# Gathers that add into their destination, and an opening with three transpose bank pairs and its first weight tile in quarters

## The chip, the cores and the metric

One Trainium2 chip, one core. The number is device time in microseconds (us) of one execution of the whole program; every run of it does the same work. The engines are named as in the profile: PE (TensorE, matmul), PEld (its weight loads), DVE (VectorE), ACT (ScalarE), POOL (GpSimd) and SP (SyncE, which here only issues DMAs).

## What is computed

One inference step of a one-layer encoder over 544 tokens (512 of a prompt, 32 of a sample), model width 1024, all in float32. Cut to what matters here:

```python
def trunk_layer(x, p, s0, k_past, v_past, lam_init):
    h = rms_norm(x, p['norm_mix'])
    z = h @ p['w_in']                      # the opening of the kernel
    ...                                    # GLA branch, differential attention
    x = x + mix @ p['w_out']
    x = x + hmoe(rms_norm(x, p['norm_ffn']), ...)

def hmoe(h, ...):
    ...                                    # top-1 of 4 groups, then top-2 of its 4 experts
    y = jnp.zeros((T + 1, D), jnp.float32).at[slot_tok].add(yb * slot_w[:, None])
    return y[:T]

y = rms_norm(x, norm_final)                # the end of the kernel
```

Each token takes the weighted outputs of two of 16 experts. Their sum, added to x, goes through the last norm.

## The kernel before

Every engine has its own hand-written program; semaphores alone order them. Tokens lie in five row tiles (`TILES`): four of 128 rows and one of 32. Matrix products are made precise by splitting each operand into a high part (rounded by ACT, `fp32r`) and a low part (the rest, made by DVE), and adding three products (`three_products`, lines 1080 to 1082).

**The opening.** ACT issues the five loads of x (line 741), then makes each tile's square sum and root (`root`, lines 756 and 757). DVE scales the tile (`scale_x`, lines 1488 and 1489). PE transposes it, eight 128x128 pieces into two PSUM banks (line 1066). ACT copies the high part out (`turned_hi`, line 763), DVE the low part (`turned_lo`, line 1494). The pairs are banks 4 and 5 and banks 6 and 7 in turn, so the transposes of tile i wait until the low part of tile i-2 is out (`s_hT`). Meanwhile the first weight tile, 1024x256 values in the buffer `ring`, is split: `take_apart(0)` is one ACT instruction of 2048 columns per partition (line 750) and one of DVE (line 1499). SP issues the load of that tile after the third tile of x has landed (`s_x[2]`, line 493), then those of two more weight tiles and eleven small parameter loads; the load of weight tile 3 stands behind them in SP's program (line 503). PE works on units: a unit is 24 matmuls of 272 columns into one of three banks (u % 3), and a weight tile of the first projection has four. Units 0 and 1 need tiles 0 to 2 of x turned, units 2 and 3 all five. Unit u waits until unit u-3 has been copied out by ACT (line 927) or DVE (line 1767). In ACT's program the split of weight tile 1 stands ahead of the copy of unit 0.

**The experts.** 16 blocks of 128 slots, each with six parts of weights of 1 MB (`raw`, loaded by SP). ACT rounds a part (line 952), DVE makes its low part (line 1896). ACT scales the output of an expert and stores it to the DRAM buffer `y_rows` (line 988). The outputs of the last two experts are not stored: they stay on the core as `y_hi` and `y_lo`, and PE adds them into each token tile through one-hot matmuls (`own_rows`, line 1453).

**The end.** The tokens whose rows come from earlier experts fetch them from `y_rows` by indirect DMAs on POOL (`rows_out`, line 683). There are two rounds k = 0 and 1, of five gathers each, one per row tile. Round 0 reads blocks 0 to 12 and waits for the store of block 12 and for a part of expert 14 (`s_part`, line 687), since its buffers `yg` lie over weight buffers. Round 1 reads blocks 0 to 13. What is fetched is then added to `x2` (the residual rows in SBUF): eight of the ten additions run on POOL (`add_rows`, line 698), two on DVE (line 1961). DVE's program has the two additions between `low_of(0)`, the low part of `y_lo` of expert 14, and the two halves of `y_lo` of expert 15 (line 1964). After them, for each row tile: DVE adds the two PSUM banks of `own_rows` to `x2` (line 2014), ACT makes the square sum and the root (lines 1058 and 1059), DVE multiplies by the root and `gfin` (`finish`, line 2005), and SP stores the tile (line 564).

## Time and profile before

| | us |
|---|---|
| median of 3 runs (lowest to highest) | 1083.39 (1082.74 to 1087.63) |
| the profiled execution | 1086.62 |
| its span from the first to the last instruction | 1084.9 |
| first product matmul starts | 24.38 |
| last expert matmul starts | 1056.52 |
| last DVE instruction starts | 1081.25 |
| PE busy in the span | 1011.6 (93%) |
| DVE, ACT, POOL busy | 636.9 (59%), 522.3 (48%), 97.6 (9%) |

A start time is counted from the start of the span. A row of a time-ordered view reads: start, duration, engine, line, operation, output <- inputs, shapes, count, and in brackets the idle time of that engine just before it with what ended it. Durations of successive matmuls overlap: the distance from start to start is the throughput.

### The profile page before, as it was taken

The numbers are of one execution on the slowest core, as the hardware profiler recorded it, in microseconds if no ns is written. First come the engines' busy times: TensorE is split into PE (matmuls) and PEld (weight loads), VectorE is DVE, ScalarE is ACT, GpSimd is POOL, SyncE is SP. The second block draws the span as 40 slices with busy tenths as digits, with TensorE's granted clock in tenths as the row PEclk, the third lists the DMA queues.
The fourth block names the chain that finished last, engine by engine and source line by source line (L and its number), as shares of the span: only waits on it lengthen the run. The fifth ranks groups of instructions, "written<-read, shape, count | busy, mean of one in ns | idle before, by whom it ended". The sixth has DMA issues, their size and how long they took to land.

```text
span 1084.9 us, 17299 instructions
## 1 busy us (share of the span) xinstructions
PE 1011.6 (93%) x7164; PEld 914.2 (84%) x7164; DVE 636.9 (59%) x910; ACT 522.3 (48%) x696; POOL 97.6 (9%) x113
## 2 busy tenths in 40 slices
PE   4999999999999989999999989993799999999994
PEld 3999999989998879888998889992588888888872
DVE  5223944332225664556442456327798888898987
ACT  5225633222224444554344523125478878787872
POOL 1200000000000000000010020000000101010167
PEclk9999999999999998999999999996799999999997
DMA  8873562556567153121874242718599999999963
GB/s 205 230 98 49 69 97 51 59 98 80 115 112 171 39 66 52 40 78 40 214 136 144 92 160 93 257 40 306 191 382 398 401 397 401 395 402 395 380 230 116
DMA packets 110646, 197.44 MB, mean 182 GB/s; under 512 B 10462, under 2 KB 55518, under 8 KB 110576
## 3 DMA queue, kind: packets, MB, share of 16 engines
q1 hardware_dynamic: 100032, 158.28, 52.4%
q0 software_dynamic: 7904, 28.58, 7.1%
q10 hardware_dynamic: 2640, 9.57, 2.2%
q8 instruction: 52, 0.85, 0.3%
q14 instruction: 18, 0.15, 0.0%
HBM read 174.92 MB, written 21.50 MB: 181 GB/s over the span
## 4 chain that ended last, share of the span: by engine, by line
PE 76%; DVE 11%; ACT 5%; issue 4%; DMA 2%; POOL 2%; ACTq 0%; DVEq 0%; POOLq 0%
PE ps L1080 22%; PE ps L1082 21%; PE ps L1081 21%; PE ps L1066 4%; PE ps L1258 1%; POOL yg L683 1%; ACT w_hi L750 1%; PE ps L1242 1%; PE ps L1212 1%; PE ps L1227 1%; DVE w_lo L1499 1%; DMA ring<-in_w_in_dram 1%; DVE prob L1686 1%; DVE lo L1896 1%; PE ps L1226 1%
## 5 line engine op out<-in xcount | busy, mean ns | idle before, releaser
L1896 DVE TENSOR_TENSOR lo<-raw,e_hi 128x2048 fp32r<-128x2048 f32 x96 | 220.0, 2300 | 34.3 <-ACT e_hi L952 34.3
L952 ACT ACTIVATE e_hi<-raw 128x2048 fp32r<-128x2048 f32 x96 | 184.0, 1918 | 60.2 <-PE ps L1082 48.7
L1080 PE MATMUL ps<-h_hi,w_hi 128*128 128x272 f32 x640 | 190.9, 298 | 1.3 <-DVE w_lo L1499 1.1
L1082 PE MATMUL ps<-h_hi,w_lo 128*128 128x272 f32 x640 | 186.3, 291 | 0.0
L1081 PE MATMUL ps<-h_lo,w_hi 128*128 128x272 f32 x640 | 185.8, 290 | 0.0
L1499 DVE TENSOR_TENSOR w_lo<-ring,w_hi 128x2048 fp32r<-128x2048 f32 x44 | 100.8, 2291 | 91.1 <-ACT w_hi L750 91.1
L1080 PEld LDWEIGHTS ps<-h_hi,w_hi 128*128 128x128 f32 x640 | 122.2, 191 | 9.1 <-issue 7.2
L1081 PEld LDWEIGHTS ps<-h_lo,w_hi 128*128 128x128 f32 x640 | 122.3, 191 | 0.2
L1082 PEld LDWEIGHTS ps<-h_hi,w_lo 128*128 128x128 f32 x640 | 121.9, 191 | 0.0
L750 ACT ACTIVATE w_hi<-ring 128x2048 fp32r<-128x2048 f32 x44 | 84.0, 1908 | 71.1 <-DMA ring<-in_w_in_dram 30.5
L1080 PE MATMUL ps<-e_hi,x_hi 128*128 128x512 f32 x264 | 106.9, 405 | 4.6 <-DVE x_lo L1901 3.8
L1080 PE MATMUL ps<-w_hi,h_hi 128*128 128x256 f32 x384 | 109.0, 284 | 0.0
L1081 PE MATMUL ps<-w_lo,h_hi 128*128 128x256 f32 x384 | 108.5, 283 | 0.0
L1082 PE MATMUL ps<-w_hi,h_lo 128*128 128x256 f32 x384 | 107.6, 280 | 0.0
L1082 PE MATMUL ps<-e_hi,x_lo 128*128 128x512 f32 x264 | 103.8, 393 | 0.0
L1081 PE MATMUL ps<-lo,x_hi 128*128 128x512 f32 x264 | 103.5, 392 | 0.0
L1080 PEld LDWEIGHTS ps<-w_hi,h_hi 128*128 128x128 f32 x384 | 72.2, 188 | 2.2 <-issue 1.6
L1082 PEld LDWEIGHTS ps<-w_hi,h_lo 128*128 128x128 f32 x384 | 72.7, 189 | 0.0
L1081 PEld LDWEIGHTS ps<-w_lo,h_hi 128*128 128x128 f32 x384 | 72.1, 188 | 0.0
L901 ACT ACTIVATE prob<-prob,att_m 128x128 f32<-128x128 f32 (+3 forms) x64 | 35.5, 555 | 67.0 <-DVE att_m L1686 67.0
L1080 PEld LDWEIGHTS ps<-e_hi,x_hi 128*128 128x128 f32 x264 | 50.0, 189 | 15.2 <-DVE x_lo L1901 4.2
L1082 PEld LDWEIGHTS ps<-e_hi,x_lo 128*128 128x128 f32 x264 | 50.0, 189 | 11.2
(418 smaller groups left out, 1985.3 us busy)
## 6 DMA issues: line engine op xcount, KB each, us to landing
ring<-in_w_in_dram SPq DMA_DIRECT2D x32, 1024.0 KB, 10.1
raw<-in_w_gate_dram SPq DMA_DIRECT2D x32, 1024.0 KB, 12.6
raw<-in_w_up_dram SPq DMA_DIRECT2D x32, 1024.0 KB, 11.8
raw<-in_w_down_dram SPq DMA_DIRECT2D x32, 1024.0 KB, 13.5
y_rows<-yo ACTq DMA_DIRECT2D x14, 512.0 KB, 6.9
y_rows<-att POOLq DMA_DIRECT2D x8, 512.0 KB, 7.7
ring<-in_w_proj_a_dram SPq DMA_DIRECT2D x4, 1024.0 KB, 5.0
kraw<-in_cache_k_dram SPq DMA_DIRECT2D x4, 1024.0 KB, 9.6
```

Source lines behind the costliest of these rows:

```text
L683: pool.indirect_dma_start(got[k][i][0:n], None, src, bass.IndirectOffsetOnAxis(idx[0:n, k, i:i + 1], 0)).then_inc(s_yg[i], 16)
L750: act.activation(w_hi[:, n % 2], tile_ring(n), ACT.Copy).then_inc(s_hi, 1)
L901: last = act.activation(p[:, a, 0:w], p[:, a, 0:w], ACT.Exp, bias=att_m[:, k % 2, a:a + 1], scale=-1.0, accum_out=att_s[:, a, k:k + 1])
L952: act.activation(e_hi[:, buf], raw_of(slot), ACT.Copy).then_inc(s_ehi, 1)
L1066: last = pe.transpose(out, src, ident[0:ident_n, 0:ident_n])
L1080: pe.matmul(out, left[0], right[0], start=first, stop=False)
L1081: pe.matmul(out, left[0], right[1], start=False, stop=False)
L1082: return pe.matmul(out, left[1], right[0], start=False, stop=final)
L1212: last = pe.matmul(ps[:, 3 + 4 * (h // 2), DV * (h % 2):DV * (h % 2) + DV], kend[0:n, i, h], va[0:n, i, DV * h:DV * h + DV], start=True, s ...
L1226: pe.matmul(out, fmA[:, h, t0:t0 + n], state, start=True, stop=False)
L1499: dve.tensor_tensor(w_lo[:, n % RING], tile_ring(n), w_hi[:, n % 2].bitcast(F32), ALU.subtract).then_inc(s_lo, 1)
L1896: dve.tensor_tensor(lo_of(slot), raw_of(slot), e_hi[:, buf].bitcast(F32), ALU.subtract).then_inc(s_elo, 1)
```

## The change

It has two independent parts.

**The opening.** The transposes use three pairs of banks (`turn_bank`: 4, 6, 2, 4, 6), so tile i waits for the low part of tile i-3. The first weight tile is split in four quarters of 512 columns (two of the eight 128-row slices each) on ACT and on DVE, and unit 0 waits for each quarter only where it needs it. The square sum and scaling of the last row tile (32 rows) move behind the high and low parts of tiles 0 to 2; on DVE behind the split of the first weight tile too. Its transposes move behind unit 0 on PE. SP issues the first weight load after x tile 1, not 2, has landed.

**The end.** The gathers write `x2` itself with `compute_op=add`, so the DMA adds. The ten `tensor_tensor` additions on POOL and DVE, the buffers `yg` and the semaphores `s_early` and `s_late` are gone. So is the wait on `s_part`. Round 1 waits, per row tile, for the landing of round 0. The DVE addition at the end waits for both gathers of its row tile.

```diff
-            b = 4 + 2 * (i % 2)
+            b = turn_bank[i]                      # turn_bank = (4, 6, 2, 4, 6)
...
-            sp.wait_ge(s_x[2], 16)
+            sp.wait_ge(s_x[1], 16)
...
-            def rows_out(k, i, idx, src):
+            def rows_added(k, i, idx, src):
                 n = TILES[i][1]
-                pool.indirect_dma_start(got[k][i][0:n], None, src,
-                                        bass.IndirectOffsetOnAxis(idx[0:n, k, i:i + 1], 0)).then_inc(s_yg[i], 16)
+                pool.indirect_dma_start(x2[0:n, i], None, src, bass.IndirectOffsetOnAxis(idx[0:n, k, i:i + 1], 0),
+                                        compute_op=ALU.add).then_inc(s_yg[i], 16)
             pool.wait_ge(s_ovi, 1)
-            pool.wait_ge(s_part, part_of(NE - 2, 3, 0)[0] + 1)
-            pool.wait_ge(s_yst, 16 * (NE - 3))
...
+            for k in range(2):
+                pool.wait_ge(s_yst, 16 * (NE - 3 + k))
+                for i in range(NTILE):
+                    if k:
+                        pool.wait_ge(s_yg[i], 16)
+                    rows_added(k, i, ysl, y_rows[0:1 + CAP * (NE - 3 + k)])
...
-                act.activation(w_hi[:, n % 2], tile_ring(n), ACT.Copy).then_inc(s_hi, 1)
+                for q in range(FIRST) if n == 0 else (None,):
+                    cols = slice(0, KC * WC) if q is None else quarter(q)
+                    act.activation(w_hi[:, n % 2, cols], tile_ring(n)[:, cols], ACT.Copy).then_inc(s_hi, 1)
...
-            for i in range(NTILE):
+            for i in range(NTILE - 1):
                 root(i)
-                if 2 <= i < 4:
-                    turned_hi(i - 2)
+            for i in range(3):
+                turned_hi(i)
+            root(NTILE - 1)
             take_apart(0)
-            for i in range(2, NTILE):
+            for i in range(3, NTILE):
                 turned_hi(i)
...
+            def turn_rows(i):
+                n, b = TILES[i][1], turn_bank[i]
                 pe.wait_ge(s_h, i + 1)
-                if i >= 2:
-                    pe.wait_ge(s_hT, i - 1)
+                if i >= 3:
+                    pe.wait_ge(s_hT, i - 2)
...
+                        if u == 0 and c % (KC // FIRST) == 0:
+                            pe.wait_ge(s_lo, c // (KC // FIRST) + 1)
...
+                if u == 0:
+                    turn_rows(NTILE - 1)
...
-            for i in range(NTILE):
+            for i in range(NTILE - 1):
                 scale_x(i)
-                if 2 <= i < 4:
-                    turned_lo(i - 2)
-            turned_lo(2)
+            for i in range(3):
+                turned_lo(i)
             take_apart(0)
+            scale_x(NTILE - 1)
...
-            for i in range(2):
-                dve.wait_ge(s_yg[i], 32)
-                dve.wait_ge(s_early, i + 1)
-                add_rows(1, i)
...
-                if i < 2:
-                    dve.wait_ge(s_late, i + 1)
-                else:
-                    dve.wait_ge(s_early, 2 * i)
+                dve.wait_ge(s_yg[i], 32)
```

The order on the engines, at the three places that matter. First ACT in the opening, from the third square sum to the second weight tile (`sq` and `stat` are the square sum, `h_hi` the high part of the turned rows, `w_hi` that of a weight tile). Before:

```order
L756 ACTIVATE sq_75,stat<-x_77 128x1024
L757 ACTIVATE stat<-stat,eps 128x1
L763 ACTIVATE h_hi<-ps 128x8x128
L756 ACTIVATE sq_75,stat<-x_77 128x1024
L757 ACTIVATE stat<-stat,eps 128x1
L763 ACTIVATE h_hi<-ps 128x8x128
L756 ACTIVATE sq_75,stat<-x_77 32x1024
L757 ACTIVATE stat<-stat,eps 32x1
L750 ACTIVATE w_hi<-ring 128x2048
L763 ACTIVATE h_hi<-ps 128x8x128 x2
L763 ACTIVATE h_hi<-ps 128x8x32
L750 ACTIVATE w_hi<-ring 128x2048
```

and with the change, from the fourth square sum:

```order
L741 ACTIVATE sq_75,stat<-x_77 128x1024
L742 ACTIVATE stat<-stat,eps 128x1
L748 ACTIVATE h_hi<-ps 128x8x128 x3
L741 ACTIVATE sq_75,stat<-x_77 32x1024
L742 ACTIVATE stat<-stat,eps 32x1
L735 ACTIVATE w_hi<-ring 128x512 x4
L748 ACTIVATE h_hi<-ps 128x8x128
L748 ACTIVATE h_hi<-ps 128x8x32
L735 ACTIVATE w_hi<-ring 128x2048
L913 ACTIVATE fmA<-ps 128x272 x2
```

The high part of row tile 2 has moved ahead of the first weight tile, which is in quarters.

Second DVE in the opening, from the third scaling on (`h_lo` and `w_lo` are low parts). Before:

```order
L1489 SCALAR_TENSOR_TENSOR x_77<-x_77,stat,gmix 128x1024
L1494 TENSOR_TENSOR h_lo<-ps,h_hi 128x8x128
L1488 RECIPROCAL stat<-stat 128x1
L1489 SCALAR_TENSOR_TENSOR x_77<-x_77,stat,gmix 128x1024
L1494 TENSOR_TENSOR h_lo<-ps,h_hi 128x8x128
L1488 RECIPROCAL stat<-stat 32x1
L1489 SCALAR_TENSOR_TENSOR x_77<-x_77,stat,gmix 32x1024
L1494 TENSOR_TENSOR h_lo<-ps,h_hi 128x8x128
L1499 TENSOR_TENSOR w_lo<-ring,w_hi 128x2048
L1494 TENSOR_TENSOR h_lo<-ps,h_hi 128x8x128
L1494 TENSOR_TENSOR h_lo<-ps,h_hi 128x8x32
```

and with the change:

```order
L1483 SCALAR_TENSOR_TENSOR x_77<-x_77,stat,gmix 128x1024
L1482 RECIPROCAL stat<-stat 128x1
L1483 SCALAR_TENSOR_TENSOR x_77<-x_77,stat,gmix 128x1024
L1488 TENSOR_TENSOR h_lo<-ps,h_hi 128x8x128 x3
L1495 TENSOR_TENSOR w_lo<-ring,w_hi 128x512 x4
L1482 RECIPROCAL stat<-stat 32x1
L1483 SCALAR_TENSOR_TENSOR x_77<-x_77,stat,gmix 32x1024
L1488 TENSOR_TENSOR h_lo<-ps,h_hi 128x8x128
L1488 TENSOR_TENSOR h_lo<-ps,h_hi 128x8x32
```

The scaling of the 32-row tile has moved behind the weight tile.

Third POOL at the end of the program, behind the last gather of expert inputs (`yg`, `yo` and `xg` are buffers for fetched rows, `x_127` is `x2`, `ysl` the row numbers). Before:

```order
L683 DMA yg<-y_rows,ysl 128x1024 x4
L683 DMA yg<-y_rows,ysl 32x1024
L698 TENSOR_TENSOR x_127<-yg,x_127 128x1024
L683 DMA yg<-y_rows,ysl 128x1024 x3
L683 DMA yo<-y_rows,ysl 128x1024
L683 DMA xg<-y_rows,ysl 32x1024
L698 TENSOR_TENSOR x_127<-yg,x_127 128x1024 x4
L698 TENSOR_TENSOR x_127<-yo,x_127 128x1024
L698 TENSOR_TENSOR x_127<-yg,x_127 32x1024
L698 TENSOR_TENSOR x_127<-xg,x_127 32x1024
```

and with the change:

```order
L684 DMA x_127<-y_rows,ysl 128x1024 x4
L684 DMA x_127<-y_rows,ysl 32x1024
L684 DMA x_127<-y_rows,ysl 128x1024 x4
L684 DMA x_127<-y_rows,ysl 32x1024
L695 TENSOR_LOAD ovi
```

POOL has only the ten gathers left.

## Rows read from the trace of the kernel before

**Rows 1.** The page, busy time of each engine and its share of the span.

```profile
PE 1011.6 (93%) x7164; PEld 914.2 (84%) x7164; DVE 636.9 (59%) x910; ACT 522.3 (48%) x696; POOL 97.6 (9%) x113
```

**Rows 2.** Chain that ended the opening, in order of time: start, duration, what.

```profile
9.11 8.91 DMA ring<-in_w_in_dram
...
24.38 0.59 PE ps L1080
```

**Rows 3.** Instructions in order of time, ACT, opening.

```profile
7.84 1.04 ACT L756 ACTIVATE sq<-x 128x1024 f32<-128x1024 f32 x1
...
9.21 1.04 ACT L756 ACTIVATE sq<-x 128x1024 f32<-128x1024 f32 x1
...
27.23 1.91 ACT L750 ACTIVATE w_hi<-ring 128x2048 fp32r<-128x2048 f32 x1 [3.51 <-DMA ring<-in_w_in_dram]
29.42 0.40 ACT L927 ACTIVATE fmA<-ps 128x272 f32<-128x272 f32 x1 [0.28 <-PE ps L1082]
...
52.35 1.92 ACT L750 ACTIVATE w_hi<-ring 128x2048 fp32r<-128x2048 f32 x1 [4.46 <-DMA ring<-in_w_in_dram]
```

**Rows 4.** Instructions in order of time, PE, opening.

```profile
9.67 3.65 PE L1066 MATMUL ps<-ident,x 128*128 128x128 f32 x16 [9.67 <-DVE x L1489]
...
16.84 1.94 PE L1066 MATMUL ps<-ident,x 128*128 128x128 f32 x8 [0.82 <-DVE h_lo L1494]
22.27 1.03 PE L1066 MATMUL ps<-ident,x 32*128 32x32 f32 x8 [3.50 <-DVE h_lo L1494]
...
28.17 0.34 PE L1081 MATMUL ps<-h_lo,w_hi 128*128 128x272 f32 x1
...
29.23 0.28 PE L1080 MATMUL ps<-h_hi,w_hi 128*128 128x272 f32 x1
...
38.26 0.29 PE L1080 MATMUL ps<-h_hi,w_hi 128*128 128x272 f32 x1
```

**Rows 5.** Instructions in order of time, DVE, end.

```profile
1046.92 3.59 DVE L1896 TENSOR_TENSOR lo<-raw,e_hi 128x2048 fp32r<-128x2048 f32 x1 [0.22 <-ACT e_hi L952]
1050.43 0.68 DVE L1915 TENSOR_TENSOR x_lo<-ps,x_hi 128x512 fp32r<-128x512 f32 x1
1051.04 2.27 DVE L1896 TENSOR_TENSOR lo<-raw,e_hi 128x2048 fp32r<-128x2048 f32 x1
...
1060.26 3.30 DVE L1961 TENSOR_TENSOR x<-yg,x 128x1024 f32<-128x1024 f32 x1 [3.25 <-POOL x L698]
...
1065.71 2.36 DVE L2014 TENSOR_TENSOR x<-ps,x 128x1024 f32<-128x1024 f32 x2 [0.82 <-PE ps L1453]
...
1078.32 1.21 DVE L2014 TENSOR_TENSOR x<-ps,x 32x1024 f32<-32x1024 f32 x1
```

**Rows 6.** Line 2005 over the run: durations in ns, minimum, median, maximum.

```profile
L2005 DVE SCALAR_TENSOR_TENSOR x<-x,stat,gfin x5: 1273/2045/3137, 1068.7 to 1081.3; 128x1024 f32<-128x1024 f32 x4, 32x1024 f32<-32x1024 f32 x1
```

**Rows 7.** Instructions in order of time, POOL, end.

```profile
1045.85 2.51 POOL L698 TENSOR_TENSOR x<-yg,x 128x1024 f32<-128x1024 f32 x1 [6.53 <-DMA yg<-y_rows,ysl]
1048.51 2.85 POOL L683 DMA_INDIRECT yg<-y_rows,ysl  x1 [0.15 <-issue]
...
1057.80 10.39 POOL L698 TENSOR_TENSOR x<-yg,x 128x1024 f32<-128x1024 f32 x4
```

**Rows 8.** Instructions in order of time, PE, end.

```profile
1051.17 0.50 PE L1080 MATMUL ps<-e_hi,x_hi 128*128 128x512 f32 x1 [0.74 <-DVE x_lo L1915]
...
1059.54 0.79 PE L1453 MATMUL ps<-y_hi,oh 128*128 128x512 f32 x1 [2.63 <-issue]
...
1064.28 0.50 PE L1453 MATMUL ps<-y_hi,oh 128*128 128x512 f32 x1 [0.35 <-DVE y_lo L1964]
```

**Rows 9.** Store of block 13 (issued 1036.20) and gather of 1035.72, to landing.

```profile
DMA to landing us min/median/max: 8.5/9.1/9.8
```

**Rows 10.** The last two weight loads, issued at 1030.3 and 1033.1, to landing.

```profile
DMA to landing us min/median/max: 6.2/8.1/10.0
```

**Rows 11.** Instructions in order of time, ACT, end: first use of those weights.

```profile
1044.98 1.91 ACT L952 ACTIVATE e_hi<-raw 128x2048 fp32r<-128x2048 f32 x1
```

More of the change, by code:

```diff
@@ L46 @@
 RING, AHEAD = 3, 2
+FIRST = 4
 NSTEP, LAG = 4 * DH, 3
@@ L215, in build @@
         y_hi, y_lo, sqf = lay(W, H, ("y_hi", [P, 2, D], F32R), ("y_lo", [P, 2, D], F32R), ("sqf", [P, D], F32))
-        yg = at(H, "yg", [P, 8, D])
-        got = [[yg[:, i] for i in range(NTILE)], [yg[:, 5], yg[:, 6], yg[:, 7], yo[:], xg[:]]]
         own_bank = (0, 2, 6, 4, 0)
@@ L316, in build @@
         s_yhi, s_ylo = sem("s_yhi"), sem("s_ylo")
-        s_cmb, s_early, s_late = sem("s_cmb"), sem("s_early"), sem("s_late")
+        s_cmb = sem("s_cmb")
         s_yg = [sem(f"s_yg{i}") for i in range(NTILE)]
@@ L436, in emptied, with quarter @@
             eng.wait_ge(s_ev[units[u]["eng"]], units[u]["count"])
+        turn_bank = (4, 6, 2, 4, 6)
+        def quarter(q):
+            return slice(KC * WC // FIRST * q, KC * WC // FIRST * (q + 1))
         def turned(i):
-            b = 4 + 2 * (i % 2)
+            b = turn_bank[i]
             return ps[:, b:b + 2].rearrange("p b (c t) -> p (b c) t", t=P)[:, :, 0:TILES[i][1]]
@@ L722, in more_rows @@
                     if i == 0:
-                        for t in range(NTILE):
-                            for k in range(2):
-                                rows_out(k, t, yso, y_rows)
+                        for k in range(2):
+                            for t in range(NTILE):
+                                pool.wait_ge(s_yg[t], 32 + 16 * k)
+                                rows_added(k, t, yso, y_rows)
             more_rows(0)
@@ L763, in turned_hi @@
                 act.activation(h_hi[:, :, t0:t0 + n], turned(i), ACT.Copy).then_inc(s_h0, 1)
-            for i in range(NTILE):
+            for i in range(NTILE - 1):
                 root(i)
-                if 2 <= i < 4:
-                    turned_hi(i - 2)
+            for i in range(3):
+                turned_hi(i)
+            root(NTILE - 1)
             take_apart(0)
-            for i in range(2, NTILE):
+            for i in range(3, NTILE):
                 turned_hi(i)
@@ L1283, in _ @@
                 if d["first"]:
-                    pe.wait_ge(s_lo, n + 1)
+                    if n:
+                        pe.wait_ge(s_lo, n + FIRST)
                     if kind == "wo" and d["nth"] == 0:
@@ L1496, in take_apart @@
             def take_apart(n):
-                dve.wait_ge(s_hi, n + 1)
-                dve.tensor_tensor(w_lo[:, n % RING], tile_ring(n), w_hi[:, n % 2].bitcast(F32), ALU.subtract).then_inc(s_lo, 1)
+                for q in range(FIRST) if n == 0 else (None,):
+                    cols = slice(0, KC * WC) if q is None else quarter(q)
+                    dve.wait_ge(s_hi, n + FIRST if q is None else q + 1)
+                    dve.tensor_tensor(w_lo[:, n % RING, cols], tile_ring(n)[:, cols], w_hi[:, n % 2, cols].bitcast(F32),
+                                      ALU.subtract).then_inc(s_lo, 1)
             dve.wait_ge(s_wr, 16)
-            for i in range(NTILE):
+            for i in range(NTILE - 1):
                 scale_x(i)
-                if 2 <= i < 4:
-                    turned_lo(i - 2)
-            turned_lo(2)
+            for i in range(3):
+                turned_lo(i)
             take_apart(0)
+            scale_x(NTILE - 1)
             for i in range(3, NTILE):
@@ L1990, in more_blocks @@
                     if i == 0:
-                        dve.wait_ge(s_early, 8)
-                        dve.wait_ge(s_late, 2)
                         for t in range(NTILE):
                             dve.wait_ge(s_yg[t], 64)
-                            for k in range(2):
-                                add_rows(k, t)
-                                dve.wait_ge(s_late, 2 + 2 * t + k + 1)
             more_blocks(0)
```

27 lines of the change are left out of this document (1 added, 26 removed).

## Prediction, made before the changed kernel ran

> **What bounds the kernel now.** I read the page first. PE is busy for 93% of the span, so DVE, ACT or POOL can gain only where PE stands still [rows 1]. The time-ordered views show two such stretches, the first 24 us and the last 28 us, and the change touches just these.
>
> In the opening the chain runs through the load of the first weight tile, issued at 9.11 and landed at 18.02, and its split, to the first product matmul at 24.38 [rows 2]. From there PE runs without a gap: unit 1 starts at 29.23 and unit 4 at 38.26, so a unit takes 3.01 us [rows 4]. Unit 0 took 4.85, since its first 16 matmuls ran at half speed: the first matmul that is clearly shorter is that of 28.17.
>
> At the end there are three losses. POOL's addition at 1045.85 [rows 7] lies over a DVE subtraction that took 3.59 us where its equal took 2.27 [rows 5]; the small subtraction behind it came late, and PE stood 0.74 us [rows 8]. Then DVE waited for POOL until 1060.26 and needed 3.30 us for one addition [rows 5], and PE waited for the `y_lo` behind it [rows 8]. Last, POOL's additions run on from 1057.80 beside DVE's multiplications of line 2005, which took 1.27 us at best and 3.14 at worst [rows 6, 7]. Line 2014, which reads PSUM and one SBUF tile, kept its 1.21 us next to the same additions [rows 5].
>
> **Opening, step by step.** SP now issues when x tile 1 is there. ACT took tile 1 at 7.84 without idle time [rows 3], so the load starts at least 1.27 us sooner than at 9.11. With the same 8.91 us it lands at 16.75; if it only queues behind the remaining x loads, at 18.02 as before.
>
> ACT has a square sum and root every 1.37 us (7.84 to 9.21) [rows 3]; four of them, with a little waiting for tile 3, end at about 12.2. PE turns tiles 0 and 1 in 3.65 us from 9.67 and needs 1.9 for tile 2 [rows 4], which with a third pair of banks follows at once: done at 15.2. The high part of tile 2 costs about 1.0 (1024 columns, like the square sum), to 16.25; the root of the last tile 1.4, to 17.65. The first quarter then costs between 0.48 (a fourth of 1.91) and 0.68 (what DVE takes for 512 columns) [rows 3, 5], to 18.2, and DVE's quarter 0.68, to 18.9. So unit 0 starts at 18.95, with the weight load no longer the last thing. If the load lands at 18.02, it starts at 19.3.
>
> The other quarters come every 0.6 to 0.7 us and PE needs 1.36 cold for the six matmuls of one, so they are hidden; that the split costs 0.2 to 0.4 more in pieces lies beside PE. Unit 0 ends at 23.8. The transposes of the last tile, formerly in PE's idle time, now stand on the path: 1.03 us cold, half of that warm; I take 0.7 since the clock has risen by then. The scaling they need follows DVE's fourth quarter, 21.0 to 22.3. Unit 1 starts at 24.5 against 29.23: **4.7 us**, with 4.3 and 5.2 for the ends named.
>
> What is late next? (1) ACT splits weight tile 1, landed at 27.23, before it copies unit 0: 27.23 + 1.91 + 0.40 = 29.5, and unit 3 wants that bank at 24.5 + 6.0 = 30.5. Slack 1.0. (2) DVE's low part and its copy of unit 1 end at 29.2 + 2.3 + 0.4 = 31.9; unit 4 starts at 33.5. Slack 1.6. (3) Weight tile 3 stands behind SP's eleven small loads and landed at 52.35 [rows 3]; split by 56.6. Its first unit is eleven after unit 1: 29.23 + 33.1 = 62.3 before, 57.6 now. Slack 1.0. All three hold even if those loads gain nothing from the earlier start. POOL's zero fill of `y_rows` still waits for the last turned tile, which moves little.
>
> A rule and the row: from 9.67 to 18.78 PE did nothing but transposes (32 of them), and the last eight still took 1.94 us, as slow as the first [rows 4]; the product matmuls were faster 3.8 us after their start. TensorE: Matmul & The Clock Gate of the Trainium skill (Part 4, PE-mode transpose) says that transposes don't count as activity for the clock. By this unit 0 stays cold and the 4.7 stands; were it wrong, the denser transposes (9.67 to 17.1 without a gap) would have raised the clock.
>
> **End, step by step.** Times are those of before; the shift by the opening comes on top.
> (a) No addition on POOL at 1045.85: the subtraction takes 2.27 instead of 3.59, its successor ends before PE's earlier part does, and the 0.74 us gap goes with the slow first matmul behind it: 0.9.
> (b) PE's 2.63 us of "issue" before 1059.54 stays: it lies after the last expert matmul, where PE's program jumps over the overflow code. But `y_lo` of expert 15 no longer waits behind the second addition. Twelve matmuls (1059.54 to about 1063.8) are followed at once by four (0.95 us and 0.15 to the result): 64.9 instead of 65.71, 0.8.
> (c) Line 2005 runs five times, 1.27 each without POOL: the profile has 3.14 at most, 2.05 in the middle and 1.27 at least [rows 6]; in order they are 3.14, 2.05, 2.04, 1.28 and 1.27. Saved: 1.87 + 0.78 + 0.77 = 3.4. Nothing else becomes late: ACT's square sum and root take about 1.5 us behind each addition and stay one tile ahead.
> Sum: **5.1 us**.
>
> The gathers remain. A plain one took 2.85 us on POOL and 9.8 to landing under load [rows 7, 9]. Round 1 starts when block 13 is stored, 1036.20 + 8.5 = 1044.7 [rows 9], instead of 1048.51. No row shows an adding DMA. Lower bound for its extra cost: nothing, as the same rows move. Upper bound: the DMA reads its destination too, so twice the traffic, 20 us to landing instead of 9.8. The first tile's is needed at 64.0: it lands at 54.5 by the lower bound and 64.7 by the upper, a loss of 0.7. The last one is issued by about 1058.7 (five at 2.8) and needed at 1078.32 less the 4.2 us won by then, 1074: it lands by 1068.5, or 1078.7, a loss of 4.7. I take the lower end, since the last weights had landed by 1040.3 [rows 10] and round 1 has the queues to itself. Round 0 is hidden: it starts up to 3 us sooner.
>
> **Sum.** 4.7 + 5.1 = 9.8 us. Of the profiled execution (1086.62, of which 1084.9 is span) 1076.8 is left; that execution was 3.2 above the median of the runs, so of 1083.39 it is **1073.6**.
>
> **Rivals.**
> *Adding gathers land late.* Up to 4.7 of the 5.1 is lost: 1078.3; half of it, 1076. For it: all adds are reads of x2 and writes back, and round 1 waits tile by tile for round 0. Against: 9 us of slack for the first.
> *The weights stream late in the opening.* One of the three slacks of 1.0, 1.6 and 1.0 is gone, since earlier loads of x, weights and the zero fill collide: a 2 to 3 us stall in units 3, 4 or 12. 1076 to 1077. This is also the case in which the change doesn't do what it says: PE starts early and waits later.
> *The clock rises on transposes.* Unit 0 takes 3.0, 1.8 less; but ACT's copy at 29.5 then comes 0.9 after unit 3 wants it: 0.9 more in all, 1072.7.
> *Slower: adding DMAs are so slow that the tail waits.* The two rounds move 4.3 MB from about 1026 on. At R MB per us the last tile is ready at 1026 + 4.3/R. It costs nothing until 1074, and the whole change turns into a loss past 1078.3 + 4.7 = 1083: R below 0.075 MB per us (75 GB/s; the store of block 13, 0.5 MB, took 8.5 us with everything around it, 62 GB/s for one of several streams [rows 9]). At 60 GB/s: 1097.7 instead of 1083, 1083.4 + 14.7 = 1098. There is a second bite: round 0 shares the queues with the last two weight loads. The one issued at 1030.3 landed at 1040.3 and ACT took it at 1044.98 [rows 10, 11], so past 4.7 us of delay PE waits as well.
>
> **How the numbers follow.** Forecast 0.60 (own range 1071 to 1076), late gathers 0.13, late weights 0.12, clock 0.07, slower 0.06, the rest unnamed noise. The slow case and the last few per cent are left out: 1070.5 to 1079. A measurement can tell 0.5% (5.4 us) from no change, so faster means below 1078.0: forecast, clock, nearly all of late weights and two thirds of late gathers, 0.85; within 0.5%: 0.09; slower 0.06.
>
> **What would show it.** Right: first product matmul near 19.0 and 16 cold ones; unit 1 at 24.5; no idle of PE before units 3, 4, 12; no gap before the last expert's second half; all of line 2005 at 1.27; first line-2014 addition released by PE and not by a DMA. Wrong: idle on PE behind weight tile 3, DVE waiting for a DMA into x2, the PE gap of 2.63 grown, or POOL taking much more than 2.9 us for a gather.

## The result, and the profile after

The changed kernel takes 1082.05 us in the median of 15 runs (1078.18 to 1084.00), against 1086.88 for the kernel before beside it. The ratio is 0.9958 (0.9945 to 0.9972). That is a gain of 4.6 us, where 9.8 were forecast, and the time lies above the range. Of the 8.5 us between 1073.6 and 1082.05, 3.5 come from the base: the forecast was counted from the median of 3 runs (1083.39), and 15 runs of the kernel before have 1086.88. The gain, 4.6 for 9.8, is what the account below is about. The span of the profiled execution went from 1084.9 to 1080.9.

| start of (us) | before | after | earlier by |
|---|---|---|---|
| first product matmul | 24.38 | 17.98 | 6.40 |
| unit 1 | 29.23 | 23.26 | 5.97 |
| split of weight tile 6 on ACT | 104.25 | 101.33 | 2.92 |
| split of weight tile 24 on ACT | 389.44 | 386.51 | 2.93 |
| last Silu on ACT | 1044.48 | 1041.78 | 2.70 |
| last expert matmul | 1056.52 | 1053.82 | 2.70 |
| first placing matmul (`own_rows`) | 1059.54 | 1058.77 | 0.77 |
| first addition of DVE from PSUM | 1065.71 | 1065.14 | 0.57 |
| last DVE instruction | 1081.25 | 1077.29 | 3.96 |

The table already names the two losses: 3 us between unit 1 and tile 6, and 2 us between the last expert matmul and the first placing matmul. The views show what stands there. The page answers to [rows 1]: POOL has lost its additions, PE is as busy as before.

```profile
PE 1009.1 (93%) x7164; PEld 913.0 (84%) x7164; DVE 628.0 (58%) x911; ACT 522.5 (48%) x699; POOL 79.6 (7%) x105
```

PE in order of time, opening (answers to [rows 4]). Unit 11 starts at 55.08, unit 12 at 59.36:

```profile
9.81 4.20 PE L1052 MATMUL ps<-ident,x 128*128 128x128 f32 x24 [9.81 <-DVE x L1483]
15.12 1.07 PE L1052 MATMUL ps<-ident,x 128*128 128x128 f32 x8 [1.11 <-DVE h_lo L1488]
17.98 0.36 PE L1069 MATMUL ps<-h_hi,w_hi 128*128 128x272 f32 x1 [1.79 <-DVE w_lo L1495]
...
23.26 0.39 PE L1069 MATMUL ps<-h_hi,w_hi 128*128 128x272 f32 x1
...
55.08 0.40 PE L1069 MATMUL ps<-h_hi,w_hi 128*128 128x272 f32 x1 [1.44 <-ACT fmA L913]
...
59.36 0.36 PE L1069 MATMUL ps<-h_hi,w_hi 128*128 128x272 f32 x1 [0.99 <-DVE fmA L1764]
```

The last two rows are idle time that before did not exist. PE waits for copies of units (`fmA`), not for weights. ACT's rows say why the copy is late (answers to [rows 3]):

```profile
26.18 1.92 ACT L735 ACTIVATE w_hi<-ring 128x2048 fp32r<-128x2048 f32 x1 [2.43 <-DMA ring<-in_w_in_dram]
28.00 0.38 ACT L913 ACTIVATE fmA<-ps 128x272 f32<-128x272 f32 x1
...
52.83 1.91 ACT L735 ACTIVATE w_hi<-ring 128x2048 fp32r<-128x2048 f32 x1 [10.80 <-DMA ring<-in_w_in_dram]
54.65 0.38 ACT L913 ACTIVATE fmA<-ps 128x272 f32<-128x272 f32 x1
```

ACT stood 10.80 us at the split of weight tile 3, and the copy of unit 8 stands behind that split in its program. DVE waits for ACT's split in the same way and copies unit 9 late. The load of tile 3 is the last row of SP's queue here, issued at the same moment as before (40.70):

```profile
27.33 8.87 SPq L460 DMA_DIRECT2D small<-in_gla_norm_dram  x4
...
40.73 18.04 SPq L507 DMA_DIRECT2D ring<-in_w_in_dram  x3
```

The end, PE in order of time (answers to [rows 8]), then ACT (answers to [rows 11]), then DVE (answers to [rows 5]), then the last two weight loads, issued at 1027.6 and 1030.4, to landing (answers to [rows 10]), then the line of `finish` over the run (answers to [rows 6]):

```profile
1051.19 0.50 PE L1069 MATMUL ps<-e_hi,x_hi 128*128 128x512 f32 x1 [0.74 <-DVE lo L1893]
...
1053.82 0.39 PE L1071 MATMUL ps<-e_hi,x_lo 128*128 128x512 f32 x1
1058.77 0.79 PE L1447 MATMUL ps<-y_hi,oh 128*128 128x512 f32 x1 [4.56 <-issue]
1059.36 0.63 PE L1447 MATMUL ps<-y_lo,oh 128*128 128x512 f32 x1
...
1064.02 0.39 PE L1447 MATMUL ps<-y_hi,oh 128*128 128x512 f32 x1
```

```profile
1046.90 1.91 ACT L938 ACTIVATE e_hi<-raw 128x2048 fp32r<-128x2048 f32 x1 [1.31 <-DMA raw<-in_w_down_dram]
```

```profile
1065.14 2.35 DVE L1995 TENSOR_TENSOR x<-ps,x 128x1024 f32<-128x1024 f32 x2 [9.43 <-PE ps L1447]
...
1077.29 1.27 DVE L1989 SCALAR_TENSOR_TENSOR x<-x,stat,gfin 32x1024 f32<-32x1024 f32 x1
```

```profile
DMA to landing us min/median/max: 12.0/14.3/16.5
```

```profile
L1989 DVE SCALAR_TENSOR_TENSOR x<-x,stat,gfin x5: 1271/1283/1285, 1068.1 to 1077.3; 128x1024 f32<-128x1024 f32 x4, 32x1024 f32<-32x1024 f32 x1
```

`finish` is at 1.28 us all five times, as forecast. But the last weight part landed 16.5 us after its issue, ACT waited 1.31 us for it, and PE's pause after the last expert matmul grew from 2.63 to 4.56 us. [Rows 10] give two loads together. Taken singly, the load issued at 1030.3 took 6.2 us in the kernel before, and the last one, issued at 1033.1, took:

```profile
DMA to landing us min/median/max: 10.0/10.0/10.0
```

So the last load landed 6.5 us later than before, counted from its issue.

### The profile page after: what moved, and what is told of

Read it like the earlier page. It is cut to its first block, busy times and chain, and to the rows that moved or that the text cites. A ratio compares the mean times of both kernels' runs of the same rounds, so it can differ in the third digit from the quotient of the medians.

```text
span 1080.9 us, 17287 instructions
## 1 busy us (share of the span) xinstructions
PE 1009.1 (93%) x7164; PEld 913.0 (84%) x7164; DVE 628.0 (58%) x911; ACT 522.5 (48%) x699; POOL 79.6 (7%) x105
## 4 chain that ended last, share of the span: by engine, by line
PE 74%; DVE 11%; ACT 5%; issue 4%; DMA 3%; SPq 3%; ACTq 0%; DVEq 0%
PE ps L1069 21%; PE ps L1071 20%; PE ps L1070 20%; PE ps L1052 4%; DMA raw<-in_w_down_dram 2%; PE ps L1247 1%; ACT w_hi L735 1%; PE ps L1231 1%; DMA ring<-in_w_in_dram 1%; DVE lo L1893 1%; PE ps L1201 1%; PE ps L1216 1%; DVE w_lo L1495 1%; DVE prob L1683 1%; SPq L460 1%
## 5 line engine op out<-in xcount | busy, mean ns | idle before, releaser
L1495 DVE TENSOR_TENSOR w_lo<-ring,w_hi 128x2048 fp32r<-128x2048 f32 (+1 forms) x47 | 101.0, 2155 | 97.1 <-ACT w_hi L735 96.9
L735 ACT ACTIVATE w_hi<-ring 128x2048 fp32r<-128x2048 f32 (+1 forms) x47 | 84.2, 1798 | 72.2 <-DMA ring<-in_w_in_dram 32.6
```

Of the source, the lines that this page charges most:

```text
L735: act.activation(w_hi[:, n % 2, cols], tile_ring(n)[:, cols], ACT.Copy).then_inc(s_hi, 1)
L1495: dve.tensor_tensor(w_lo[:, n % RING, cols], tile_ring(n)[:, cols], w_hi[:, n % 2, cols].bitcast(F32), ALU.subtract).then_inc(s_lo, 1)
```

## The experiments

Two questions: where do the 3 us of the opening go, and why is the pause at the end longer? My theory for the first was SP's order (small loads ahead of weight tile 3); for the second, that the adding gathers slow other DMAs, the fetch of PE's instructions among them. To tell the parts apart without the scatter of whole runs, each profile gives three numbers: by how much the split of weight tile 24 (389 us) starts earlier than before, the same for the last Silu, and the stretch from the last Silu to the last DVE instruction.

| kernel | median (range) | ratio, 95% interval | tile 24 | Silu | stretch |
|---|---|---|---|---|---|
| before | 1086.88 (1082.51 to 1088.51) | | 0 | 0 | 36.77 |
| after | 1082.05 (1078.18 to 1084.00) | 0.9958 (0.9945 to 0.9972) | 2.93 | 2.70 | 35.51 |
| 1 opening alone | 1082.43 (1080.18 to 1085.41) | 0.9980 (0.9966 to 0.9994) | 2.38 | 6.45 | 36.79 |
| 2 end alone | 1085.53 (1077.35 to 1087.26) | 0.9981 (0.9959 to 1.0003) | -0.01 | 0.21 | 36.46 |
| 3 small loads on POOL | 1080.26 (1076.09 to 1083.87) | 0.9946 (0.9927 to 0.9965) | 2.25 | 4.80 | 33.36 |
| 4 gathers without add | 1078.39 (1076.38 to 1082.50) | 0.9940 (0.9918 to 0.9962) | 2.69 | 5.26 | 31.79 |
| 5 no second round | 1076.49 (1073.90 to 1080.73) | 0.9894 (0.9873 to 0.9916) | 2.51 | -0.95 | 29.95 |
| 6 twelve matmuls ahead of the jump | 1077.43 (1075.23 to 1081.13) | 0.9918 (0.9895 to 0.9941) | 1.57 | 4.27 | 29.66 |
| 7 late first round | 1078.51 (1077.35 to 1079.78) | 0.9922 (0.9901 to 0.9942) | 0.81 | 2.94 | 30.46 |
| 8 small loads behind tile 3 | 1079.14 (1077.35 to 1085.23) | 0.9930 (0.9906 to 0.9954) | 4.31 | 4.72 | 35.98 |
| 9 = 6 + 8 | 1076.41 (1074.34 to 1077.65) | 0.9909 (0.9890 to 0.9928) | 3.60 | 5.61 | 32.23 |
| 10 = 6 + 7 + 8 | 1077.09 (1076.79 to 1078.90) | 0.9922 (0.9904 to 0.9941) | 0.94 | 3.44 | 30.37 |
| 11 copies ahead of the split | 1080.90 (1077.14 to 1083.19) | 0.9955 (0.9936 to 0.9974) | 0.56 | 2.57 | 35.80 |
| 12 before, with edit 6 | 1087.11 (1082.72 to 1091.02) | 1.0005 (0.9988 to 1.0022) | -0.56 | -0.85 | 36.91 |
| 13 zero writes late | 1079.86 (1075.71 to 1081.10) | 0.9928 (0.9902 to 0.9953) | 3.80 | 3.36 | 34.34 |
| 14 = 6 + 13 | 1072.99 (1070.99 to 1073.98) | 0.9876 (0.9852 to 0.9900) | 6.68 | 9.34 | 30.49 |
| 15 before, with edit 13 | 1086.63 (1082.29 to 1087.65) | 0.9993 (0.9977 to 1.0009) | 0.02 | -0.64 | 36.75 |

Each ratio is taken against runs of the kernel before that were made beside it; their medians were 1086.3 to 1087.3. Against the changed kernel only numbers 5, 6, 7, 9, 10 and 14 have intervals that lie apart from its own. What numbers 3, 4, 8, 11 and 13 say, they say by their traces.

### 1 and 2, each part alone

The first has only the edits to the opening, the second only those to the end.

> The opening of the changed kernel with the end of the kernel before. My theory: PE reaches unit 1 at about 23.3 to 24.5 us instead of 29.2, but 3.0 us are given back where units 11 and 12 wait for copies that stand behind the split of weight tile 3 on ACT and DVE; what is left is 2.9 us, 1084.0 against 1086.9, ratio 0.9973. Rival, that the opening is worth what was forecast (4.7) or what unit 1 shows (6.0) and the end eats the rest: 1081 to 1082, ratio 0.9945 to 0.9957.

> The end of the changed kernel with the opening of the kernel before. My theory: line 2005's partner takes 1.28 us five times (3.4 gained), but adding gathers occupy the DMA engines longer, so that the last weight load lands later than its use and PE's stop after the last expert matmul is longer than 2.63 us; 1.9 us are left, 1085.0, ratio 0.9983. Rival, that the end alone brings the forecast 5.1 us, since the collisions come only from PE being earlier: 1081.8, ratio 0.9953.

Each part alone gives about 0.2%, and together they give 0.42%. As far as intervals of 0.14% and 0.22% to either side can tell, they add. Neither interval reaches what was forecast for its part (4.7 and 5.1 us). With the opening alone PE has the same two gaps (1.16 and 1.00). With the end alone the pause is 5.90 us.

### 3 and 8, SP's small loads

Number 3 has POOL issue them, ahead of its wait on `s_mz`. Number 8 leaves them on SP:

```diff
-                if n == RING:
-                    small_loads()
...
+            small_loads()                         # with pool.dma_start in place of sp.dma_start
             pool.wait_ge(s_mz, 1)
```

```diff
-                if n == RING:
+                if n == RING + 1:
                     small_loads()
```

> The changed kernel with the eleven small parameter loads issued by POOL instead of SP, so that SP issues the load of weight tile 3 once tile 0 is used up. My theory: that load is issued at about 32.5 us instead of 40.7 and lands by 45, ACT no longer waits 10.8 us for it, units 11 and 12 don't stand, and 3.0 us more are gained than by the changed kernel: 1079, ratio to the kernel before 0.993. Rival, that the DMA engines and not SP's program hold that load back (zero fill, small descriptors): it lands near 50 whoever issues what, and the time stays at 1082 (ratio 0.9958) or gets worse.

> The changed kernel with SP's eleven small parameter loads issued after the load of weight tile 3 instead of ahead of it. Theory (half of what the opening gained is given back because weight tile 3's load is issued at 40.7 us, behind those loads, so that ACT's split of it holds up the copy of unit 8 and DVE's split the copies of unit 9): the load is issued near 33 us, ACT no longer waits at it, PE's two gaps near 55 and 59 us (1.44 and 0.99) are gone, and the time falls by 1.5 to 2.5 us, to 1079.5 to 1080.5. Rival (the gaps come from the two engines' own work, not from the landing): ACT's wait at tile 3 shrinks but the gaps stay, time near 1082. A second rival: the small loads become late instead, and the constants block at about 55 us waits.

On POOL they collide with the first weight tile: unit 1 starts at 26.88, but then no gap follows. Tile 3 landed at 50.6 and not by 45, as the rival had it, though its load was issued at 36.22. Behind tile 3 they give the largest start up to 389 us so far (4.31), but PE now stops at other places. It stops 1.47 us at 29.91 for a copy that stands behind the split of tile 1, whose load landed at 27.66. And it stops 0.67 us at 57.97, because DVE's constants block, ahead of a copy, now waits for the small loads themselves, which was the second rival:

```profile
55.99 0.23 DVE L1519 CUSTOM_DVE_ANT_0 lamt<-lamt 128x64 f32<-128x64 f32 x1 [3.92 <-DMA lamt<-in_lambda_k_dram]
```

So late loads are the cause, and SP's order only part of it.

### 11, the order on ACT and DVE

```diff
+                if held and d["eng"] == "A":            # the same with "D" on DVE
+                    take_apart(held.pop())
                 for what in hooks.get(u, []):
                     do(*what)
                 if d["last"] and d["tile"] + AHEAD < len(wtiles):
-                    take_apart(d["tile"] + AHEAD)
+                    if d["tile"] + AHEAD == 3:
+                        held.append(3)
+                    else:
+                        take_apart(d["tile"] + AHEAD)
```

> The changed kernel with only the order of ACT and DVE changed at one place: the split of weight tile 3 stands behind the copy of unit 8 on ACT and behind the copy of unit 9 on DVE, instead of ahead of them; SP's order and so the landing of tile 3 near 52 us are as in the changed kernel. Theory (the gaps of PE at 55 and 59 us come from copies that stand behind a split that waits for its load): both gaps (1.44 and 0.99) go, though the load is as late as before, and units from 389 us on run 4 to 5 us ahead of the kernel before instead of 2.93; ratio 0.993 to 0.995, 1.5 to 2.4 us under the changed kernel. Rival (PE lacks the split itself): the gaps stay or move to unit 12, the first that needs tile 3.

The two gaps went, and this one came (PE, in order of time):

```profile
60.25 0.60 PE L1075 MATMUL ps<-h_hi,w_hi 128*128 128x272 f32 x1 [2.65 <-DVE w_lo L1501]
```

This is unit 12, the first that needs tile 3. Mending the order alone is worth nothing: the tile itself is too late, and one pause of 2.65 us stands where 1.44 and 0.99 were. The rival was right. Most of the further loss at 389 us (0.56 left, for 2.93) is the clock: behind this pause fifteen matmuls ran at half rate, granted clock 0.54 from 60 to 63 us, which cost about 1.6 us. In the changed kernel it stayed at 1.00.

### 13 and 15, POOL's writes of zeros

What holds the loads? The DMA queues of the changed kernel between 28 and 40 us, columns: packets, MB, share of the 16 DMA engines:

```profile
q0 software_dynamic: 1134, 4.07, 86.4%
q1 hardware_dynamic: 2185, 0.16, 13.1%
```

q0 carries what POOL issues: eight writes of 0.5 MB of zeros to `y_rows`, which nobody reads before the end. SP's small loads (q1) crawl beside them. The edit, in the changed kernel (13) and in the kernel before (15):

```diff
-            pool.wait_ge(s_hT, NTILE)
+            pool.wait_ge(s_w[2], 32)              # weight tile 5 has landed
             pool.dma_start(y_rows[0:1]...
```

> The changed kernel with one wait exchanged: POOL's nine writes of zeros to y_rows wait for the landing of weight tile 5 instead of for the last split of h, so they run near 78 to 92 us instead of 25 to 40. Theory (these writes hold SP's small loads, and so the issue and the landing of weight tile 3): tile 3's load is issued before 36 us and lands before 48, ACT's wait at it is under 5 us, both PE gaps near 55 and 59 us are gone, and from tile 6 on the program runs 4.5 to 6 us ahead of the kernel before instead of 2.93; 2 to 3 us under the changed kernel, ratio 0.992 to 0.994. Rival (SP is held by its own small packets): the load is issued at 39 us or later as now, gaps and time as in the changed kernel. A second rival: the writes only move the collision to the loads of tiles 6 and 7.

> The kernel before with the same single wait exchanged: the writes of zeros held until weight tile 5 has landed. Theory: in the kernel before PE has no gap near 55 us, so an earlier tile 3 is worth nothing, ratio 0.999 to 1.001. Rival (the writes slow more than tile 3, such as the first product or the split of tile 1, which ACT waits 3.51 us for): unit 1 starts earlier than 29.2 us and the ratio is under 0.998.

In number 13 q1 alone is at work from 28 to 40 us, SP issues tile 3's load at 34.65, and ACT waits at the split for PE, no longer for the load:

```profile
q1 hardware_dynamic: 3402, 0.78, 41.7%
```

```profile
46.75 1.92 ACT L735 ACTIVATE w_hi<-ring 128x2048 fp32r<-128x2048 f32 x1 [2.67 <-PE ps L1071]
```

PE has no gap up to 100 us, and what unit 1 had won (29.23 to 25.31, 3.92) is still there at 389 us (3.80). That is less than the 4.5 to 6 expected, since unit 1 itself came late in this profile, at a cold clock. The kernel before gains nothing by the same edit: the writes cost it nothing because its slack covered them. By the traces this settles the opening; in the timed runs the 0.3% more than the changed kernel lies within the scatter.

### 4, 5, 7 and 6, the end

Number 4 (the gathers overwrite `x2`, so that the row fetched last stands there alone), 5 (round 0 only, so that the rows of the second round are left out) and 7 (the first round later):

```diff
-                                        compute_op=ALU.add).then_inc(s_yg[i], 16)
+                                        ).then_inc(s_yg[i], 16)
```

```diff
-                for i in range(NTILE):
-                    if k:
-                        pool.wait_ge(s_yg[i], 16)
+                for i in range(NTILE) if k == 0 else ():
                     rows_added(...
```

```diff
+            pool.wait_ge(s_raw[part_of(NE, 5, 0)[3]], part_of(NE, 5, 0)[4])
             for k in range(2):
```

Number 6, on PE (the overflow code, which uses the banks, repeats the loop):

```diff
+            pe.wait_ge(s_ylo, 1)
+            for i in range(3):
+                for b in range(2):
+                    own_rows(i, 0, b)
             pe.wait_ge(s_ovi, 1)
             n_ovf = pe.value_load(...
...
             more_blocks(0)
-            pe.wait_ge(s_ylo, 1)
-            for i in range(3):
-                for b in range(2):
-                    own_rows(i, 0, b)
```

> The changed kernel with gathers that overwrite x2 instead of adding to it; so the expert rows of earlier blocks and the residual are not summed, all else runs. My theory: a plain packet of 4 KB takes 0.17 us of a DMA engine against 0.31 for an adding one, so the last weight load lands before 1041 us, PE has no stop of 0.74 us there, and the stop behind the last expert matmul is back at 2.6 us from 4.56: 1.5 to 2.8 us less than the changed kernel, 1080, ratio 0.9935. Rival, that the longer stop has nothing to do with adding: the stop stays at 4.5 us and at most 0.8 us is gained, ratio 0.995.

> The changed kernel without the second round of adding gathers, so expert 14's rows are left out of the output. Theory (the adding gathers in flight slow what PE and ACT fetch at the end): only five adding gathers are left and they lie at 1023 to 1035 us, so the gap of PE ahead of the first placing matmul falls from 4.56 us to about 2.7, ACT's wait on the last weight part (1.31) falls little since that load is issued during the first round, and the time falls by 2 to 3.5 us against the changed kernel, to 1078.5 to 1080. Rival (the gap has to do with the phase of the run, not with gathers): the gap stays at 4 us or more and the time within 1 us of 1082. What the sum of rows cost at the end is untouched, since DVE has the same adds.

> The changed kernel with the first round of adding gathers held back until the last weight part has landed. Theory (the first round delays the last two weight loads, which land 12.0 and 16.5 us after their issue instead of 10.0 and 6.2): the two loads land as before the change, ACT's wait of 1.31 us on raw and PE's stop of 0.74 us go, but now ten gathers run back to back from about 1037 to 1055, PE's gap at the jump stays at 4 us or more, and the last adds of DVE may wait on gathers; time 1080 to 1083. Rival (the two loads are late for another reason, such as their own earlier issue beside the others): the last load still lands 12 us or more after its issue and ACT waits over 1 us.

> The changed kernel with the 12 placing matmuls of expert 14 for the first three row tiles written ahead of PE's jump over the overflow code, so that PE's queue holds 12 matmuls while it reads the block count and jumps. Theory (PE's pause of 4.56 us is a jump that is slow while the gathers run, and all of it lies on the path): the matmuls run in the pause, the first add of DVE comes 2.5 to 4.5 us sooner, time 1078 to 1080. Rival (the end waits on the last rows that POOL gathered or on expert 15's conversion of y_lo, not on PE): DVE's first add stays near 1065 and the time within 1 us of 1082.

The first placing matmul behind the pause, in the order 4, 5, 7, 6:

```profile
1053.26 0.50 PE L1446 MATMUL ps<-y_hi,oh 128*128 128x512 f32 x1 [2.65 <-issue]
```

```profile
1059.19 0.50 PE L1445 MATMUL ps<-y_hi,oh 128*128 128x512 f32 x1 [1.83 <-DVE y_lo L1955]
```

```profile
1055.02 0.50 PE L1448 MATMUL ps<-y_hi,oh 128*128 128x512 f32 x1 [2.09 <-DVE y_lo L1958]
```

```profile
1054.21 0.39 PE L1425 MATMUL ps<-y_lo,oh 128*128 128x512 f32 x1
1056.49 0.50 PE L1425 MATMUL ps<-y_hi,oh 128*128 128x512 f32 x1 [1.90 <-issue]
```

Without the add the pause is as before. Without the second round it is 1.83 us. For 5 and 7 the profile names `y_lo`, but this matmul needs only the `y_lo` of expert 14, which was done at 1055.80 and 1050.99, before PE fell idle; so it is the same jump, shorter. In number 6 it lies behind twelve matmuls. In all three of 5, 6 and 7 the stretch falls to about 30 us. Number 7 also settles the late weight load: its last two loads landed after 5.5 us and ACT's wait is gone.

```profile
DMA to landing us min/median/max: 5.4/5.5/5.5
```

In number 5, which keeps round 0 where it was, ACT still waited 0.82 us for that load: round 0 is what delays it. In number 4, whose round 0 is plain, the last load took 12.0 us. So of the 6.5 us by which it is later in the changed kernel, 4.5 are the add, and the rest stays without it. Two expectations failed. In 5 I expected a pause of about 2.7 us. In 7, where gathers run through the jump, I expected 4 us or more; it was 2.09. The queue's rows give a reason. In number 2, whose pause is the longest, q8 ("instruction", 0.85 MB in 52 packets on the page of the changed kernel) brought nothing from 1054 to 1060, while q0 filled the engines, and its packet came in the first microsecond in which q0 fell off:

```profile
q0 software_dynamic: 325, 1.16, 103.8%
```

```profile
q0 software_dynamic: 41, 0.09, 47.9%
q8 instruction: 1, 0.02, 6.2%
q14 instruction: 2, 0.02, 6.0%
```

In number 7, q0 fell to 62.1% from 1052 to 1053, between its two rounds, and a packet came there; but one came at 1049 too, with q0 at 91.2%. So it is not q0's share alone that holds the packet; in the changed kernel it came with q0 at 92.2%.

Windows of 0.1 us show a closer tie. In 15 of the 17 profiles PE's first matmul behind the pause starts about 2.5 us (2.45 to 2.55) after a packet of q8 begins; only in numbers 5 (2.85) and 12 it does not. What differs is when that packet comes. With plain gathers (before, 1, 4, 15) it comes 0.0 to 0.2 us after PE fell idle, and without a second round (5) 1.0 us ahead of that. With adding gathers in flight (after, 2, 3, 8, 11, 13) it comes 1.4 to 3.5 us after. So about 2.5 us of the pause follow the packet, and what makes it longer is the lateness of the packet behind adding gathers.

Runtime: NRT & Kernel Launch of the Trainium skill (Instruction fetch mechanics) says that a taken branch to code outside the fetched window forces a DMA fetch before execution goes on. The rows fit that. Which engine a packet belongs to they show only by this tie.

### 12, the same matmuls ahead of the jump in the kernel before

> The kernel before with one edit: its 12 placing matmuls of expert 14 for the first three row tiles stand ahead of PE's jump over the overflow code. Theory (a jump costs PE 2.63 us here even without adding gathers, because its code has to be loaded; only the rest of the 4.56 us comes from the gathers): the gap falls to about 0 to 1 us and the kernel before gains 1.5 to 2.6 us, ratio 0.9975 to 0.9985. Rival (in the kernel before the end waits on POOL's own add and on DVE's add, not on PE): DVE's first add stays at its distance from the last Silu (21.2 us) and the ratio is 1.000.

No gain. The pause moved behind the next wait, for the `y_lo` that stands behind POOL's and DVE's additions:

```profile
1065.32 0.79 PE L1431 MATMUL ps<-y_hi,oh 128*128 128x512 f32 x1 [4.69 <-DVE y_lo L1969]
```

So the 2.63 us of [rows 8] cost the kernel before nothing by themselves; they do once the additions are gone.

### 9, 10 and 14, put together

> The changed kernel with two edits: SP's small parameter loads after the load of weight tile 3, and the 12 placing matmuls of expert 14 ahead of PE's jump. Theory (the two losses, one in the opening and one at the jump, are separate): the gains add, unit 4 and what follows run 4 us or more ahead of the kernel before up to 389 us, and the stretch from the last Silu to the last add of DVE is near 30 us as with the second edit alone; time 1.5 to 2 us under the version with the second edit alone, so 0.988 to 0.990 of the kernel before. Rival (the end is bound by something fixed, such as the last gathers): the gain of the opening is lost again at the end, and the ratio stays at 0.992.

> As the version with two edits, and the first round of adding gathers held back until the last weight part has landed. Theory: ACT no longer waits for that part (1 to 2 us in the versions whose first round runs at 1021 to 1035 us), which is worth 0.5 to 1 us more, unless the second round, which then ends near 1058, is what the last row tiles wait for; ratio 0.986 to 0.990. Rival (the gathers become last): DVE's later adds wait on POOL or on the queue, the stretch from the last Silu to the last add grows beyond 31 us, and the ratio is 0.991 or more.

> The changed kernel with the writes of zeros held until weight tile 5 has landed, and with the 12 placing matmuls of expert 14 ahead of PE's jump. Theory: the two losses are separate and both are mended, so the time is 9 to 11 us under the kernel before, as the forecast sum had it, ratio 0.988 to 0.991. Rival (the gains do not add, something at the end is fixed): ratio 0.992 as with the second edit alone.

Numbers 9 and 10 add little to number 6, against both expectations. Edit 8 moved the stop of the opening instead of ending it: DVE's constants block waited 4.12 and 4.48 us for the small loads, PE stood 2.00 and 2.35 us, and the clock fell behind that pause (granted clock 0.57 from 57 to 60 us and 0.65 from 60 to 63 us). In 10 DVE's first addition waits for a gather (4.51 us, `x<-y_rows`): a late first round and hidden matmuls together make the gathers the last thing. Number 14 is the best version: 14 us below the kernel before and 9 below the changed one, the intervals of both comparisons far apart. It gains more than the 9 to 11 us expected. Of its 15.7 us of span, 6.68 are there at 389 us and 6.28 in the last stretch. The other 2.7 are the clock, below.

## Why the prediction was wrong

**Start of unit 1, forecast 24.5: 23.26.** The steps were as told, and the two differences are of the clock. The first 24 transposes took 4.20 us and the next eight 1.07, half of [rows 4], so unit 0 started 1.0 sooner than forecast. (The last thing before it was then no longer ACT, but DVE's three low parts, which ran to 17.2.) And twelve of its 24 matmuls were at full rate. "By this unit 0 stays cold" was not so in this profile, though nothing but transposes had run. TensorE: Matmul & The Clock Gate of the Trainium skill (Part 4, PE-mode transpose) says that they don't count as activity; the rows disagree in ten profiles with this opening, and agree in three (3, 6 and 13, where all 32 took 6.4 to 6.6 us). Stretches 18 to 21 and 21 to 24 us; columns: length, PE busy (and instructions), granted clock (1.00 is 2.4 GHz, 0.50 is 1.2), DMA share, GB/s; the changed kernel, then number 13, then 14:

```profile
18.00:21.00 3.00, 3.00 (x19) 0.75 0.99 103
21.00:24.00 3.00, 3.00 (x21) 0.68 0.87 179
```

```profile
18.00:21.00 3.00, 2.19 (x10) 0.53 0.96 119
21.00:24.00 3.00, 3.00 (x15) 0.50 0.80 137
```

```profile
18.00:21.00 3.00, 2.36 (x19) 1.00 0.92 126
21.00:24.00 3.00, 3.00 (x28) 1.00 0.77 156
```

Unit 1 started at 25.31 in number 13 and at 22.43 in 14, with the same code up to there.

**"All three hold": the third did not. This is the step that failed first.** Weight tile 3 landed at 52.83, as [rows 3] had it. But I asked only when the split ends and when unit 12 wants it, "slack 1.0", and left out what stands behind the waiting split: ACT's copy of unit 8, for which unit 11 waits from 53.64 on, and DVE's constants block and copy of unit 9, for which unit 12 waits. With a fixed landing of 52.8, every microsecond that PE comes sooner becomes idle time. The slack itself was not there either: unit 12 was due 33.1 behind unit 1, at 56.4, and DVE's split ended at 57.1 (number 11, where only the split counts, lost 2.65 us at unit 12). Six profiles with this opening left 0.8 to 2.9 us at 389 us, for 4.7 forecast. The landing itself varied between profiles, 52.8 to 54.8 us. The zero fill, of which I wrote that it "moves little", is what pins it. The rival of late weights, held at 0.12, named the place (a slack of 1.0 gone near unit 12) and the 2 to 3 us. Its reason, that earlier loads collide, was not the one: the load was issued as before (40.73 against 40.70) and landed 0.5 us later, and PE came 6 us sooner.

**(a), 0.9: nothing.** The 3.59 us subtraction is 2.29 now, but PE stops 0.74 us as before, for a weight part that landed late. The "second bite" was the right mechanism, and put only in the slow case. Its slack of 4.7 us, and with it "the last weights had landed by 1040.3", paired the landings of [rows 10] with the wrong loads. The load issued at 1030.3 landed after 6.2 us, and the last one after 10.0, at 1043.1, which is 5.1 ahead of ACT's use of it at 1048.18. It now takes 6.5 us more.

**(b), 0.8 gained: 2.1 lost.** From the last expert matmul to DVE's first addition it took 9.19 us before and takes 11.32 now. The 0.8 for `y_lo` was there, but two things outweighed it. "PE's 2.63 us of issue stays": it grew to 4.56, 1.9 more. And the 12 placing matmuls behind it ran at half clock nearly to the last, about six of them before, 1.0 more. I had taken the pause for a fixed cost of the program.

**(c), 3.4: 3.39.** From the first to the last DVE instruction of the end 15.54 us became 12.15.

**Adding gathers at no extra cost: mis-sized, at another place than feared.** No row tile waited for a gather in the changed kernel. But a packet costs more, and the others pay. Queue q0 of the changed kernel from 1047 to 1054, where all gathers add, and of the kernel before from 1054 to 1060, where they are plain:

```profile
q0 software_dynamic: 360, 1.34, 101.1%
```

```profile
q0 software_dynamic: 454, 1.61, 80.5%
```

The share times 16 engines and the stretch, by the packets, gives 0.31 us for an adding packet of 4 KB and 0.17 for a plain one. I took the bound "nothing" for the gathers themselves and never asked what their load does to the other queues.

In all: 2.93 of 4.7 in the opening, of which 0.23 was lost again by the last Silu, and 1.26 of 5.1 at the end, 3.96 of 9.8. The timed ratio says 4.6.

## What to carry to other kernels

When a waiting instruction has slack, check what is queued behind it on the same engine, not only who needs its result. A start that moves forward is worth only what the next fixed landing lets through; look in the DMA queues for large transfers that nobody needs soon and that share those microseconds. Moving additions from an engine into the DMA takes them off the engine, but makes the queue slower for everyone: place such transfers where no load and no jump is close behind, and put independent work ahead of a jump.

## What the runs showed that I had not expected

**The clock in mid-program differs from profile to profile.** Between tile 24 and tile 26 the profiles shift by about 2 us against each other, with the same code there. The stretch from 400 to 425 us, of the changed kernel and then of number 1 (columns as above):

```profile
400.00:425.00 25.00, 22.94 (x149) 0.80 0.31 52
```

```profile
400.00:425.00 25.00, 21.20 (x165) 1.00 0.38 60
```

PE has a pause of 1.6 to 1.9 us there, and 16 transposes behind it; in some executions the clock is at 2.4 GHz behind the pause, in others at 1.2. A second such stretch lies near 630 us. The two are worth 2.3 and 1.5 us between these profiles, with 0.4 more by 770 us. Less the 0.55 us by which number 1 is behind at 389 us, that is the 3.75 us by which it is ahead at the last Silu. The same stretches give number 14 the 2.7 us that no edit explains. What decides it I could not tell: the start of the stretch doesn't (2.38 and 2.69 us early had the full clock, 2.51 and 2.93 the low one). In number 14 all five runs had a high mean clock (0.978 or 0.979; the kernel before beside it 0.965 to 0.975), so whether its 2.7 us are luck or come with its timing is open. Single profiles of this kernel can't be compared to better than 3 or 4 us as a whole, but stretch by stretch they can.

**A pause can be free.** The 2.63 us at PE's jump had nothing ahead of them but "issue" in the kernel before, and filling them gained nothing (1.0005); the same edit after the change was worth 4.3 us (0.9918 against 0.9958).
